# RWKV pairs of a hybrid block: triangular inverses in three Horner steps of four blocks, Gram and low-rank products on 64 array rows

## The chip, the cores and the metric

The kernel runs on one core of a Trainium2 chip. The metric is the device time of the whole program in microseconds (us), start to end. TensorE (PE) multiplies, VectorE (DVE), ScalarE (ACT) and GpSimd (POOL) compute elementwise, SyncE (SP) issues most of the transfers. The engines run their own instruction streams and meet through semaphores.

## The reference

One layer: an RWKV-7 branch and a Mamba-2 branch on the same normalized input, gated and summed, then a mixture of experts, then a final norm. 512 tokens, width 1024, float32. The change is inside the RWKV-7 recurrence, which runs per head of 64 columns (16 heads):

```python
def _wkv7(r, decay, k, v, a_vec, b_vec):
    '''RWKV-7 generalized delta rule, all (B, S, H, N):
    S_t = S_{t-1} (diag(w_t) + a_t b_t^T) + v_t k_t^T ;  y_t = S_t r_t'''
...
    def step(state, inp):
        r_t, w_t, k_t, v_t, a_t, b_t = inp
        sa = jnp.einsum('bhvk,bhk->bhv', state, a_t)
        state = (state * w_t[:, :, None, :] + sa[..., None] * b_t[:, :, None, :]
                 + v_t[..., None] * k_t[:, :, None, :])
        return state, jnp.einsum('bhvk,bhk->bhv', state, r_t)
...
    w = -jax.nn.softplus(-(w0 + jnp.tanh(w_lo) @ w_decay2)) - 0.5
    a = jax.nn.sigmoid(a0 + a_lo @ w_iclr2)
    g = jax.nn.sigmoid(g_lo) @ w_gate2
```

## The kernel before

**Stages.** After a set-up (norm, transposes, masks, the first projections) the program works through 8 *pairs* (two RWKV heads, 128 columns, each pair all 512 tokens as 4 token tiles of 128), then 4 Mamba groups, then the merge of the branches, then the experts. Seven pairs come from a loop body with `more=True`, which also prepares the next pair; the eighth has `more=False`. Every engine's order is the order of the code, with waits on counted semaphores; nothing is scheduled by a tool.

**One pair on TensorE.** Token-major transposes of b, k (L1432), the projection of the next pair's r (`next_projection`, 8 products of 128x128 by 128x512), transposes of v, a bonus product, then:

- the *Gram products* (8 of 128x128 by 128x512): for each token tile j, b and k against `ar`, which holds four forms of a and r, each zeroed outside one head, so that one product over all 128 array rows gives both heads apart. GpSimd makes `ar` (L492, four products per pair). They go round four PSUM banks (`GRAM_BANKS`), and VectorE takes each out under a triangular mask into `gb` or `gk` (L1001);
- the next pair's second projection;
- the *triangular inverses*: 8 matrices of 128x128 (4 tiles, 2 heads), held in two halves q of four (`gi`), doubled in block size in 6 levels. A level is: transpose `gi` (L1464), copy it out as `hi` (DVE L1011), multiply the off-diagonal blocks `bm` with it, copy out as `xt` (ACT L684), multiply with `gi`, and add into `gi` (DVE L1020). `bm` is `gb` times the mask of the level, by GpSimd (L504);
- the state recurrence over the 4 tiles (L1031 to L1048 on VectorE) mixed with half the third projection, the gate's low-rank product, the rest of the projection, and at the pair's end the transposes of the normalized head output (L1541), which wait for VectorE's head norm (L1055 to L1067).

**Work of the next pair in the gaps.** Between the levels VectorE does the next pair's elementwise terms: `shift_rk` (L938), `exponents` (L948, L949, L951), `scaled_k` (L956), `inverse_norm` (L960, L961), `unit_kk` (L965, L966); in the head norm `decayed_ar` (L971, L973) and `decayed_bk` (L978, L979). TensorE puts the decay and rate low-rank products and the norm product `kk_norm` (one 128x512 product each) into levels 1, 2 and 3. ScalarE evaluates their functions behind its `xt` copies.

```python
for lv in range(1, LEVELS + 1):          # VectorE
    for q in range(2):
        dve.wait_ge(g_mm, c * 12 + 2 * (lv - 1) + q + 1)
        V.tensor_tensor(gi[:, q * 512:(q + 1) * 512], gi[:, q * 512:(q + 1) * 512], bk[5 + q], ALU.add
                        ).then_inc(g_ready, 1)
    if lv < LEVELS:
        copy_h(lv)
        if more and lv > 1:
            [exponents, scaled_k, inverse_norm, unit_kk][lv - 2](c + 1, link)
```

Every float32 product shows as two MATMUL instructions in the trace, a transpose as one.

Of the kernel before, what the change touches and what calls it, by code (L numbers as in the profile page):

```python
# [43 lines left out]
LEVELS = 6  # L44


def hybrid_block_kernel(nc, a, out):

    ctx = ExitStack()
    with ctx:  # L50
# [31 lines left out]
        level_mask = [kc(P) for _ in range(LEVELS + 1)]  # L82
# [27 lines left out]
        def w_cols(mat, kt0, col):  # L110
# [13 lines left out]
        eq_blocks = [ks(P) for _ in range(LEVELS + 2)]  # L124
# [7 lines left out]
        lw_w = kr(D_MODEL)  # L132
        lw_a = kr(D_MODEL)
# [8 lines left out]
        a_t, r_t, b_t, k_t = kr(SEQ), kr(SEQ), kr(SEQ), kr(SEQ)  # L142
        ar = kr(TILES * 4 * P).rearrange("p (j f t) -> p j f t", j=TILES, f=4)
# [4 lines left out]
        lora_c = [kr(P) for _ in range(3)]  # L148
        y_c, y_sq, y_3 = kr(SEQ), kr(SEQ), kr(SEQ)
        km = taker(ymT_t)  # L150
        gb = km(TILES * 512).rearrange("p (j f t) -> p j f t", j=TILES, f=4)
        gk = km(TILES * 512).rearrange("p (j f t) -> p j f t", j=TILES, f=4)
        bm = [km(8 * P).rearrange("p (j f t) -> p j f t", j=TILES, f=2) for _ in range(2)]
        xt, gi, hi = km(8 * P), km(8 * P), kr(8 * P)
        lev8 = [m.unsqueeze(1).unsqueeze(1).broadcast_to([P, TILES, 2, P]) for m in level_mask]
        ident8 = ident.unsqueeze(1).unsqueeze(1).broadcast_to([P, TILES, 2, P])
        gi4 = gi.rearrange("p (j f t) -> p j f t", j=TILES, f=2)
# [85 lines left out]
        (nrm_ready, kscale_ready, centered, exps_ready, ar_ready, bonus_mm, bonus_ready, tok_tr) = (  # L243
            sem(n) for n in "nrm_ready kscale_ready centered exps_ready ar_ready bonus_mm bonus_ready tok_tr".split())
        (tok_ready, gram_mm, gram_ready, bm_ready, g_ready, h_ready, h_tr, xt_mm) = (
            sem(n) for n in "tok_ready gram_mm gram_ready bm_ready g_ready h_ready h_tr xt_mm".split())
        (xt_ready, g_mm, x1_mm, x1_ready, u_mm, u_ready, d_mm, s_ready) = (
            sem(n) for n in "xt_ready g_mm x1_mm x1_ready u_mm u_ready d_mm s_ready".split())
# [73 lines left out]
        def _(sp):  # L322
# [26 lines left out]
            sp.dma_start(lw_w[0:DECAY_LORA], a["w_decay2"][0]).then_inc(lora_in, 16)  # L349
            sp.dma_start(lw_a[DECAY_LORA:P], a["w_iclr2"][0]).then_inc(lora_in, 16)  # L350
# [109 lines left out]
        def _(pool):  # L460
            link = chain(pool, pool_step, 0)
# [10 lines left out]
            link(nc.gpsimd.memset(lw_w[DECAY_LORA:P], 0.0))  # L472
            link(nc.gpsimd.memset(lw_a[0:DECAY_LORA], 0.0))


            def low_rank_columns(i, n):
                nc.gpsimd.tensor_copy(lora_c[i], [lw_w, lw_a, lw_g][i][:, bass.ds(n * P, P)]).then_inc(lorac_ready, 1)
# [8 lines left out]
            def pair(c, more):  # L486

                pool.wait_ge(terms, c * 6 + 4)
                for f, src in enumerate([a_t, r_t]):
                    for h in range(2):  # L490
                        own = head_ones[:, h * RWKV_HEAD:h * RWKV_HEAD + 1]
                        nc.gpsimd.tensor_tensor(ar[:, :, 2 * f + h, :], src.rearrange("p (j t) -> p j t", j=TILES),  # L492
                                                own.unsqueeze(2).broadcast_to([P, TILES, P]), ALU.mult).then_inc(ar_ready, 1)
                if more:
                    low_rank_columns(0, c + 1)
                    low_rank_columns(1, c + 1)

                pool.wait_ge(ginit_ready, c + 1)
                m4 = gb[:, :, 0:2, :]
                for lv in range(1, LEVELS + 1):  # L500
                    if lv >= 3:

                        pool.wait_ge(xt_mm, c * 12 + 2 * (lv - 2))
                    nc.gpsimd.tensor_tensor(bm[lv % 2], m4, lev8[lv], ALU.mult).then_inc(bm_ready, 1)  # L504
                    if lv == 2:
                        low_rank_columns(2, c)
                if more:
                    products(c + 1)
# [5 lines left out]
            pool.wait_ge(pool_step, 2)  # L514
            low_rank_columns(0, 0)
            low_rank_columns(1, 0)
# [83 lines left out]
        def _(act):  # L600
# [71 lines left out]
            def pair(c, more):  # L672
# [7 lines left out]

                for lv in range(1, LEVELS + 1):
                    for q in range(2):
                        act.wait_ge(xt_mm, c * 12 + 2 * (lv - 1) + q + 1)
                        nc.scalar.activation(xt[:, q * 512:(q + 1) * 512], bk[3 + q], ACT.Copy).then_inc(xt_ready, 1)  # L684
                    if more and lv <= 4:
                        [decay_gate, rate_and_squares, norms, decays][lv - 1](c + 1)
# [148 lines left out]
        def _(dve):  # L835
# [51 lines left out]
            for n in range(1, LEVELS + 2):  # L887
# [7 lines left out]
            for n in range(LEVELS + 1):  # L895
                link(V.tensor_tensor(eq_tmp, eq_blocks[n + 1], eq_blocks[n], ALU.subtract))
                link(V.tensor_tensor(level_mask[n], eq_tmp, tri2[:, 0:P], ALU.mult))
# [83 lines left out]
            def pair(c, base, more):  # L981
# [14 lines left out]
                t4 = tri2.rearrange("p (k t) -> p k t", k=2).unsqueeze(2).broadcast_to([P, 2, 2, P])  # L996
                for n in range(8):
                    j, of_k = n // 2, n % 2
                    dst = (gk if of_k else gb)[:, j].rearrange("p (k h) t -> p k h t", k=2)
                    dve.wait_ge(gram_mm, c * 8 + n + 1)  # L1000
                    V.tensor_tensor(dst, bk[GRAM_BANKS[n % 4]].rearrange("p (k h t) -> p k h t", k=2, h=2), t4, ALU.mult  # L1001
                                    ).then_inc(gram_ready, 1)

                dve.wait_ge(gram_ready, c * 8 + 8)
                link(V.tensor_tensor(bm[0], gb[:, :, 0:2, :], lev8[0], ALU.mult))
                done(dve, V.tensor_tensor(gi4, bm[0], ident8, ALU.add), ginit_ready, c + 1)  # L1006

                def copy_h(lv):
                    for q in range(2):
                        dve.wait_ge(h_tr, c * 12 + 2 * lv + q + 1)  # L1010
                        V.tensor_copy(hi[:, q * 512:(q + 1) * 512], bk[3 + q]).then_inc(h_ready, 1)  # L1011

                copy_h(0)
                if more:
                    shift_rk(c + 1, link)

                for lv in range(1, LEVELS + 1):
                    for q in range(2):
                        dve.wait_ge(g_mm, c * 12 + 2 * (lv - 1) + q + 1)
                        V.tensor_tensor(gi[:, q * 512:(q + 1) * 512], gi[:, q * 512:(q + 1) * 512], bk[5 + q], ALU.add  # L1020
                                        ).then_inc(g_ready, 1)
                    if lv < LEVELS:
                        copy_h(lv)
                        if more and lv > 1:
                            [exponents, scaled_k, inverse_norm, unit_kk][lv - 2](c + 1, link)
# [339 lines left out]
        def _(pe):  # L1365
# [49 lines left out]
            def decay_lora(n):  # L1415

                mm(bk[7], lora_c[0], lo_wa, True, True).then_inc(lora_mm, 1)

            def rate_lora(n):
                pe.wait_ge(shifted, n * 3 + 1)  # L1420
                mm(bk[0], lora_c[1], lo_wa, True, True).then_inc(lora_mm, 1)
# [7 lines left out]
            def pair(c, more):  # L1429
# [18 lines left out]
                pe.wait_ge(ar_ready, c * 4 + 4)  # L1448
                pe.wait_ge(tok_ready, c * 3 + 3)
                for n in range(8):  # L1450
                    j, of_k = n // 2, n % 2
# [14 lines left out]

                for q in range(2):
                    transpose_g(q)
                pe.wait_ge(bonus_ready, c + 1)
                for lv in range(1, LEVELS + 1):  # L1470
                    pe.wait_ge(bm_ready, c * LEVELS + lv)
                    for q in range(2):
                        pe.wait_ge(h_ready, c * 12 + 2 * (lv - 1) + q + 1)
                        for k in range(4):
                            b_blk = bm[lv % 2][:, 2 * q + k // 2, k % 2, :]
                            last = mm(bk[3 + q][:, k * P:(k + 1) * P], b_blk, hi[:, q * 512 + k * P:q * 512 + (k + 1) * P], k == 0, k == 3)
                        last.then_inc(xt_mm, 1)
                    if more:

                        if lv == 1:  # L1480
                            pe.wait_ge(lorac_ready, c * 3 + 4)
                            decay_lora(c + 1)
                        elif lv == 2:
                            rate_lora(c + 1)
                        elif lv == 3:
                            kk_norm(c + 1)
                    for q in range(2):
                        pe.wait_ge(xt_ready, c * 12 + 2 * (lv - 1) + q + 1)
                        for k in range(4):
                            o = q * 512 + k * P  # L1490
# [319 lines left out]
```

## Time and profile before

| what | value |
|---|---|
| device time, median of 3 runs | 2106.62 us (2105.05 to 2107.2) |
| profiled execution, its span | 2106.8 us |
| PE busy | 1921.4 us, 91% of the span |
| DVE / ACT / POOL busy | 748.2 / 448.1 / 296.3 us |
| pairs, about 80 to 746 us: PE / DVE busy | 614.6 / 382.6 us of 666 |
| granted TensorE clock there | 0.98 of full speed |
| DMA share there / in the last 956 us | 0.11 / 0.71 |
| a middle pair, L1541 to L1541 (411.03 to 495.26 us) | 84.2 us |

The span of the profiled execution lies within the three timed runs, so sums made in the trace can be set against the median without a correction. Starts are microseconds from the start of the span. In a timeline, a row is a run of like instructions on one engine; the bracket says how long the engine had been idle before and whose instruction ended that. A MATMUL's shown length is longer than the step to the next one, as they are pipelined, so what a product costs is read from the starts of rows, not from their lengths.

### The profile page before, as it was taken

What the parts mean: (1) busy time and instruction counts of PE and PEld (TensorE: products, weight loads), DVE (VectorE), ACT (ScalarE), POOL (GpSimd) and SP (SyncE); (2) the same over time, 40 slices, a digit from 0 to 9 for tenths busy, and PEclk for the clock granted to TensorE, in tenths of its full rate; (3) what the DMA queues carried; (4) which work ended last, traced back from release to release, by engine and by line L of the source; (5) the groups of instructions that cost most, each with busy time, mean ns of one, the idle gap of its engine ahead of it and who ended that gap; (6) DMA issues with size and microseconds to landing.
All of it is one profiled execution on the core that took longest, in us unless ns stands there. A gap on an engine that the chain in (4) does not pass through costs nothing.

```text
span 2106.8 us, 20927 instructions
## 1 busy us (share of the span) xinstructions
PE 1921.4 (91%) x7840; PEld 1083.7 (51%) x7840; DVE 748.2 (36%) x1229; ACT 448.1 (21%) x660; POOL 296.3 (14%) x241
## 2 busy tenths in 40 slices
PE   6898999899899989999969999995799999999993
PEld 3375675665766744444434444443455555555551
DVE  6566565564655437565460000013000000000003
ACT  4233233332331133423320000001111111111111
POOL 0223232232231201112110000001000000000001
PEclk9999999999999999999989999997788888888886
DMA  3202202101000042231402232533599999999994
GB/s 115 91 11 80 70 10 80 60 20 30 10 20 20 1 130 90 60 101 48 120 21 70 79 80 71 208 103 159 199 371 374 373 375 373 369 374 381 374 370 140
DMA packets 144188, 317.60 MB, mean 151 GB/s; under 512 B 8986, under 2 KB 117756, under 8 KB 131356
## 3 DMA queue, kind: packets, MB, share of 16 engines
q1 hardware_dynamic: 136524, 291.41, 39.2%
q0 software_dynamic: 7584, 25.70, 3.4%
q8 instruction: 20, 0.33, 0.1%
q14 instruction: 12, 0.10, 0.0%
q10 hardware_dynamic: 48, 0.07, 0.0%
HBM read 289.30 MB, written 27.85 MB: 151 GB/s over the span
## 4 chain that ended last, share of the span: by engine, by line
PE 81%; DVE 12%; issue 2%; ACT 2%; DMA 2%; POOL 1%; DVEq 0%; SPq 0%; POOLq 0%; ACTq 0%
PE bank L1369 78%; DVE ymT L1020 2%; PE bank L1464 1%; PE bank L1432 1%; DVE arena L951 1%; DVE arena L979 1%; DVE arena L1011 1%; DVE arena L1191 0%; DVE arena L1067 0%; DMA ring<-in_w_in 0%; DVE arena L1128 0%; DVE arena L1125 0%; DVE arena L948 0%; DVE ygT L1346 0%; DVE arena L1102 0%
## 5 line engine op out<-in xcount | busy, mean ns | idle before, releaser
L1369 PE MATMUL bank<-hT,ring 128*128 128x512 f32 x1312 | 593.6, 604 | 8.2 <-DMA ring<-in_w_in 5.4
L1369 PE MATMUL bank<-arena,ymT 128*64 128x512 f32 (+2 forms) x2816 | 563.6, 498 | 11.9 <-DVE ymT L1020 6.2
L1369 PEld LDWEIGHTS bank<-arena,ymT 128*64 128x64 f32 (+1 forms) x2816 | 273.2, 173 | 280.8 <-issue 253.4
L1369 PEld LDWEIGHTS bank<-hT,ring 128*128 128x128 f32 x1312 | 248.7, 194 | 302.6 <-issue 293.1
L1369 PE MATMUL bank<-arena 128*64 128x128 f32 (+2 forms) x1016 | 235.2, 411 | 21.9 <-DVE arena L1136 12.3
L1369 PE MATMUL bank<-const,ymT 64*128 64x64 f32 x768 | 190.0, 412 | 27.9 <-DMA ymT<-xs_d 25.8
L1369 PEld LDWEIGHTS bank<-const,ymT 64*128 64x128 f32 x768 | 183.9, 329 | 54.2 <-DMA ymT<-xs_d 26.1
L1330 DVE COPY ymT<-bank 64x512 f32<-64x512 f32 x32 | 22.2, 693 | 513.5 <-PE bank L1369 513.5
L1369 PEld LDWEIGHTS bank<-arena 128*128 128x128 f32 (+1 forms) x1016 | 127.1, 179 | 121.9 <-issue 76.4
L504 POOL TENSOR_TENSOR ymT<-ymT,const 128x1024 f32<-128x1024 f32 x48 | 115.2, 2407 | 274.8 <-DVE ymT L1006 164.1
L1369 PE MATMUL bank<-ymT,ring 128*128 128x512 f32 x256 | 111.2, 592 | 0.0
L819 ACT ACTIVATE ymT<-bank 64x512 f32<-64x512 f32 x32 | 18.9, 590 | 378.3 <-PE bank L1369 378.3
L1369 PEld LDWEIGHTS bank<-ymT 128*128 128x128 f32 x768 | 91.1, 191 | 10.0 <-issue 10.0
L1369 PE MATMUL bank<-ymT 128*128 128x128 f32 x768 | 95.1, 277 | 0.0
L1213 DVE TENSOR_TENSOR arena<-arena,bank 128x512 f32<-128x512 f32 x8 | 5.5, 687 | 252.2 <-PE bank L1369 252.2
L1020 DVE TENSOR_TENSOR ymT<-ymT,bank 128x512 f32<-128x512 f32 x96 | 65.3, 686 | 71.2 <-PE bank L1369 69.7
L684 ACT ACTIVATE ymT<-bank 128x512 f32<-128x512 f32 x96 | 57.3, 597 | 152.2 <-PE bank L1369 152.2
L578 POOL DMA_DIRECT2D xs_d<-ymT x32 | 16.9, 529 | 461.6 <-DVE ymT L1330 461.6
L1369 PEld LDWEIGHTS bank<-ymT,ring 128*128 128x128 f32 x256 | 48.6, 190 | 61.2 <-issue 61.2
L1011 DVE COPY arena<-bank 128x512 f32<-128x512 f32 x96 | 64.7, 687 | 38.9 <-PE bank L1464 34.7
L1464 PE MATMUL bank<-const,ymT 128*128 128x128 f32 x384 | 60.4, 284 | 17.3 <-DVE ymT L1020 17.3
L532 POOL TENSOR_TENSOR arena<-arena 128x1024 f32<-128x1024 f32 x12 | 28.0, 2347 | 277.6 <-ACT arena L728 184.3
(290 smaller groups left out, 1391.7 us busy)
## 6 DMA issues: line engine op xcount, KB each, us to landing
arena<-in_w_e SPq DMA_DIRECT2D x96, 2048.0 KB, 14.1
ring<-in_w_in SPq DMA_DIRECT2D x82, 512.0 KB, 3.9
xs_d<-ygT SPq DMA_DIRECT2D x25, 512.0 KB, 6.2
ymT<-xs_d POOLq DMA_DIRECT2D x34, 256.0 KB, 9.6
arena<-acs_d SPq DMA_DIRECT2D x4, 2048.0 KB, 7.2
ring<-in_w_mamba_o SPq DMA_DIRECT2D x16, 512.0 KB, 3.7
xs_d<-ymT POOLq DMA_DIRECT2D x32, 256.0 KB, 7.9
ring<-in_w_rwkv_o SPq DMA_DIRECT2D x8, 512.0 KB, 3.9
```

The source lines that it names most:

```text
L504: nc.gpsimd.tensor_tensor(bm[lv % 2], m4, lev8[lv], ALU.mult).then_inc(bm_ready, 1)
L532: nc.gpsimd.tensor_tensor(c_sb[j % 2], e_bc[:, :, j * P:(j + 1) * P], xbcT[:, 5, j * P:(j + 1) * P].unsqueeze(1).broadcast_to([P, 8, P]), ...
L684: nc.scalar.activation(xt[:, q * 512:(q + 1) * 512], bk[3 + q], ACT.Copy).then_inc(xt_ready, 1)
L819: nc.scalar.activation(y_out[u][:, 0:512], bk[4][0:BLOCK, :], ACT.Copy).then_inc(ycopy_a, 1)
L951: V.tensor_tensor(cp, cc, sigw, ALU.subtract).then_inc(centered, 1)
L979: V.tensor_tensor(k_t, k2, e_b, ALU.mult).then_inc(terms, 1)
L1011: V.tensor_copy(hi[:, q * 512:(q + 1) * 512], bk[3 + q]).then_inc(h_ready, 1)
L1020: V.tensor_tensor(gi[:, q * 512:(q + 1) * 512], gi[:, q * 512:(q + 1) * 512], bk[5 + q], ALU.add).then_inc(g_ready, 1)
L1330: V.tensor_copy(y_out[u][:, 512:1024], bk[5][BLOCK:P, :]).then_inc(ycopy_b, 1)
L1369: return T.matmul(dst, lhsT, rhs, start=start, stop=stop, skip_group_check=True)
L1432: last = T.transpose(bk[b][:, j * P:(j + 1) * P], src[:, j * P:(j + 1) * P], ident)
L1464: last = T.transpose(bk[3 + q][:, k * P:(k + 1) * P], gi[:, o:o + P], ident)
```

## The change

- **Inverses.** The 6 doublings become 3 steps (`STEPS`), each growing the blocks fourfold (2 to 8 to 32 to 128). A step transposes `gi`, multiplies the off-diagonal part of all four blocks with it (`nt`, taken out by ScalarE), and then applies three Horner products: z1 = G + N G, z2 = G + N z1, G = G + N z2 (`horner` on TensorE, `sums` on VectorE, which add PSUM to `gi`). Per pair that is 96 products of 128x128 as before (3 x 4 x 8 for 6 x 2 x 8) and 24 transposes for 48. VectorE's copies and sums stay 24 of 128x512; GpSimd's mask products become 3 for 6, and wait for the last Gram copy (`gram_ready`), not for `gi`.
- **Next pair's work** moves: `shift_rk` stays in the first step; `scaled_k` stands ahead of the sums of the second step and `exponents` behind its first sums; `inverse_norm` ahead of the sums of the third and `unit_kk` behind its first sums. Both low-rank products stand in the first step, `kk_norm` between the transposes and the first product of the second.
- **Gram.** a and r of both heads lie side by side; each head is multiplied on its own 64 array rows (partitions 0 to 63, 64 to 127), 256 columns at a time, the two heads into different banks. 16 products of 64 rows by 256 columns for 8 of 128 rows by 512. GpSimd's four `ar` products are gone.
- **Low rank.** The decay and rate products use 64 rows each, with one copy on GpSimd for two, and no memsets of the unused halves.
- **Set-up.** 4 masks for 7: 6 VectorE operations fewer (L896, L897).

```diff
-LEVELS = 6
+STEPS = 3
...
-                for f, src in enumerate([a_t, r_t]):
-                    for h in range(2):
-                        own = head_ones[:, h * RWKV_HEAD:h * RWKV_HEAD + 1]
-                        nc.gpsimd.tensor_tensor(ar[:, :, 2 * f + h, :], src.rearrange("p (j t) -> p j t", j=TILES),
-                                                own.unsqueeze(2).broadcast_to([P, TILES, P]), ALU.mult).then_inc(ar_ready, 1)
                 if more:
                     low_rank_columns(0, c + 1)
-                    low_rank_columns(1, c + 1)
-
-                pool.wait_ge(ginit_ready, c + 1)
+
+                pool.wait_ge(gram_ready, c * 8 + 8)
...
+                def sums(s, r):
                     for q in range(2):
...
+                        half = slice(q * 512, (q + 1) * 512)
+                        dve.wait_ge(z_mm, c * 18 + s * 6 + r * 2 + q + 1)
+                        V.tensor_tensor([z1, z2, gi][r][:, half], gi[:, half], bk[[5, 3, 5][r] + q], ALU.add).then_inc(z_sum, 1)
+
+                for s in range(STEPS):
+                    copy_h(s)
+                    if more:
+                        if s == 0:
+                            shift_rk(c + 1, link)
+                        elif s == 1:
+                            scaled_k(c + 1, link)
+                        else:
+                            inverse_norm(c + 1, link)
+                    sums(s, 0)
+                    if more and s == 1:
+                        exponents(c + 1, link)
+                    if more and s == 2:
+                        unit_kk(c + 1, link)
+                    sums(s, 1)
+                    sums(s, 2)
...
-                for n in range(8):
-                    j, of_k = n // 2, n % 2
-                    if n >= 4:
-                        pe.wait_ge(gram_ready, c * 8 + n - 3)
-                    mm(bk[GRAM_BANKS[n % 4]], (k_t if of_k else b_t)[:, j * P:(j + 1) * P],
-                       ar[:, j].rearrange("p f t -> p (f t)"), True, True).then_inc(gram_mm, 1)
+                for j in range(TILES):
+                    tj = slice(j * P, (j + 1) * P)
+                    if j >= 2:
+                        pe.wait_ge(gram_ready, c * 8 + 2 * j - 2)
+                    for of_k in range(2):
+                        for h in range(2):
+                            own = slice(h * RWKV_HEAD, (h + 1) * RWKV_HEAD)
+                            last = mm(bk[GRAM_BANKS[(2 * j + h) % 4]][:, of_k * 256:(of_k + 1) * 256],
+                                      (k_t if of_k else b_t)[own, tj], ar[own, :, tj], of_k == 0, of_k == 1)
+                            if of_k:
+                                last.then_inc(gram_mm, 1)
...
+                def horner(s, r):
+                    for q in range(2):
+                        if r == 0:
+                            pe.wait_ge(nt_ready, c * 6 + 2 * s + q + 1)
+                        else:
+                            pe.wait_ge(z_sum, c * 18 + s * 6 + (r - 1) * 2 + q + 1)
+                        for k in range(4):
+                            o = q * 512 + k * P
+                            last = mm(bk[[5, 3, 5][r] + q][:, k * P:(k + 1) * P], nt[:, o:o + P], [gi, z1, z2][r][:, o:o + P], k == 0, k == 3)
+                        last.then_inc(z_mm, 1)
...
+                    if more and s == 0:
+                        pe.wait_ge(lorac_ready, c * 2 + 2)
+                        loras(c + 1)
+                    for r in range(3):
+                        horner(s, r)
```

On TensorE, the Gram products of a pair before, behind the bonus product (`arena` holds b, k and `ar`):

```order
L1369 MATMUL bank<-arena 128x512 [waits tok_ready,ar_ready]
L1369 MATMUL bank<-arena 128x512 x3
...
L1369 MATMUL bank<-arena 128x512 [waits gram_ready]
...
L1369 MATMUL bank<-hT,ring 128x512 [waits w_loaded1]
L1369 MATMUL bank<-hT,ring 128x512 x7
```

and with the change:

```order
L1375 MATMUL bank<-arena 128x256 [waits tok_ready]
L1375 MATMUL bank<-arena 128x256 x7
...
L1375 MATMUL bank<-arena 128x256 [waits gram_ready]
L1375 MATMUL bank<-arena 128x256 x3
...
L1375 MATMUL bank<-hT,ring 128x512 [waits w_loaded1]
L1375 MATMUL bank<-hT,ring 128x512 x7
```

The wait for GpSimd's `ar` is gone; of the waits for a freed bank, two are left for four, each for two copies.

On VectorE, the next pair's exponents before, in the gap behind the copies of the transposed inverse (L1011) and ahead of the sums of level 3 (L1020):

```order
L1011 COPY arena<-bank 128x512 [waits h_tr]
...
L1011 COPY arena<-bank 128x512 [waits h_tr]
L948 SCALAR_TENSOR_TENSOR arena<-const,arena 128x512 [waits lora_read]
...
L949 TENSOR_TENSOR arena<-arena 128x512 [waits dve_step]
...
L951 TENSOR_TENSOR arena<-arena 128x512 [waits dve_step]
L1020 TENSOR_TENSOR ymT<-ymT,bank 128x512 [waits g_mm] x2
```

and with the change, in the second step (L1014 are the sums, L954 is `scaled_k`, L946 to L949 the exponents):

```order
L954 TENSOR_TENSOR arena<-arena 128x512 [waits kscale_ready]
...
L1014 TENSOR_TENSOR arena<-ymT,bank 128x512 [waits z_mm]
...
L1014 TENSOR_TENSOR arena<-ymT,bank 128x512 [waits z_mm]
L946 SCALAR_TENSOR_TENSOR arena<-const,arena 128x512 [waits lora_read]
...
L947 TENSOR_TENSOR arena<-arena 128x512 [waits dve_step]
...
L949 TENSOR_TENSOR arena<-arena 128x512 [waits dve_step]
...
L1014 TENSOR_TENSOR arena<-ymT,bank 128x512 [waits z_mm]
```

The exponents now stand between two pairs of sums that follow each other directly on TensorE; `unit_kk` stands so in the third step.

## Rows read from the trace of the kernel before

**Rows 1.** Waits of TensorE from 80 to 746 us: total us, times, longest.

```profile
PE bank L1541 <- DVE arena L1067: 23.2, 8, 3.3
```

**Rows 2.** Timeline of a middle pair, TensorE: start us, length, instructions, idle before.

```profile
411.03 1.09 PE L1541 MATMUL bank<-const,arena 128*128 128x128 f32 x4 [3.29 <-DVE arena L1067]
...
422.62 8.05 PE L1369 MATMUL bank<-arena 128*128 128x512 f32 x18
430.50 7.03 PE L1369 MATMUL bank<-hT,ring 128*128 128x512 f32 x16
437.37 1.04 PE L1464 MATMUL bank<-const,ymT 128*128 128x128 f32 x8
438.75 2.05 PE L1369 MATMUL bank<-arena,ymT 128*128 128x128 f32 x16 [0.35 <-DVE arena L1011]
440.64 1.02 PE L1369 MATMUL bank<-arena 128*128 128x512 f32 x2
441.50 1.95 PE L1369 MATMUL bank<-ymT 128*128 128x128 f32 x16
...
456.96 1.25 PE L1464 MATMUL bank<-const,ymT 128*128 128x128 f32 x8 [1.36 <-DVE ymT L1020]
...
473.64 0.66 PE L1369 MATMUL bank<-arena,ymT 128*128 128x64 f32 x4 [0.78 <-DVE ymT L1020]
```

**Rows 3.** The same pair's VectorE and GpSimd, levels 1 to 6.

```profile
424.89 1.35 DVE L1001 TENSOR_TENSOR ymT<-bank,const 128x512 f32<-128x512 f32 x2
...
442.60 0.69 DVE L1020 TENSOR_TENSOR ymT<-ymT,bank 128x512 f32<-128x512 f32 x1 [1.98 <-PE bank L1369]
...
451.61 1.22 DVE L948 TENSOR_TENSOR_SCAN arena<-const,arena 128x512 f32<-128x512 f32 x1
453.04 2.72 POOL L504 TENSOR_TENSOR ymT<-ymT,const 128x1024 f32<-128x1024 f32 x1 [3.72 <-PE bank L1369]
453.59 2.72 DVE L951 TENSOR_TENSOR arena<-arena 128x512 f32<-128x512 f32 x1
469.66 1.74 DVE L965 RECIPROCAL arena<-arena 128x256 f32<-128x256 f32 x1
```

**Rows 4.** The head norm ahead of L1541, VectorE and GpSimd.

```profile
406.33 5.45 POOL L492 TENSOR_TENSOR arena<-arena,const 128x512 f32<-128x512 f32 x4 [17.08 <-DVE arena L973]
406.88 0.52 DVE L1062 TENSOR_SCALAR const<-const 128x8 f32<-128x8 f32 x1
...
407.92 1.52 DVE L979 TENSOR_TENSOR arena<-arena 128x512 f32<-128x512 f32 x1
409.59 1.30 DVE L1067 TENSOR_TENSOR arena<-arena,const 128x512 f32<-128x512 f32 x1
```

**Rows 5.** Between the Gram products and the levels, VectorE and GpSimd.

```profile
431.43 1.22 DVE L1005 TENSOR_TENSOR ymT<-ymT,const 128x1024 f32<-128x1024 f32 x1
...
433.99 4.65 POOL L504 TENSOR_TENSOR ymT<-ymT,const 128x1024 f32<-128x1024 f32 x2 [21.74 <-DVE ymT L1006]
```

**Rows 6.** The last pair, `more=False`, TensorE.

```profile
687.31 1.04 PE L1464 MATMUL bank<-const,ymT 128*128 128x128 f32 x8
...
720.21 0.66 PE L1369 MATMUL bank<-arena,ymT 128*128 128x64 f32 x4 [0.78 <-DVE ymT L1020]
```

**Rows 7.** Products on a part of the array: Mamba outputs, then the experts.

```profile
816.32 5.43 PE L1369 MATMUL bank<-hT,ring 128*128 128x512 f32 x12
821.68 2.02 PE L1369 MATMUL bank<-arena 128*64 128x128 f32 x32
...
1518.14 5.93 PE L1369 MATMUL bank<-const,ymT 64*128 64x64 f32 x24
```

**Rows 8.** Set-up: groups of 38 to 43.5 us, then two starts on the timeline.

```profile
L896 DVE TENSOR_TENSOR arena<-arena 128x128 f32<-128x128 f32 x7 | 2.0, 293 | 0.2
...
44.42 0.74 DVE L906 TENSOR_SCALAR arena<-bank,const 32x512 f32<-32x512 f32 x1
46.18 0.61 ACT L625 ACTIVATE arena<-arena 32x512 f32<-32x512 f32 x1
```

More of the change, by code:

```diff
@@ L81, in hybrid_block_kernel @@
         neg_tri = kc(P)
-        level_mask = [kc(P) for _ in range(LEVELS + 1)]
+        pair_mask = kc(P)
+        step_mask = [kc(P) for _ in range(STEPS)]
         not_start = kc(SEQ)
@@ L123, in hybrid_block_kernel @@
         col_f, col_sh = ks(1), ks(1)
-        eq_blocks = [ks(P) for _ in range(LEVELS + 2)]
+        eq_blocks = [ks(P) for _ in range(8)]
         idx_i = ctx.enter_context(nc.sbuf_tensor("idx_i", [P, 2 * (P + 1)], I32))
@@ L131, in hybrid_block_kernel @@
         kr = taker(arena)
-        lw_w = kr(D_MODEL)
-        lw_a = kr(D_MODEL)
+        lw_wa = kr(D_MODEL)
+        z1 = kr(8 * P)
         lw_g = kr(D_MODEL)
@@ L679, in pair @@
                     scale_rk(c + 1)
-                for lv in range(1, LEVELS + 1):
+                for s in range(STEPS):
                     for q in range(2):
[L683 to L686, printed above, removed]
+                        act.wait_ge(nt_mm, c * 6 + 2 * s + q + 1)
+                        nc.scalar.activation(nt[:, q * 512:(q + 1) * 512], bk[3 + q], ACT.Copy).then_inc(nt_ready, 1)
+                    if more and s == 0:
+                        decay_gate(c + 1)
+                        rate_and_squares(c + 1)
+                    if more and s == 1:
+                        norms(c + 1)
+                        decays(c + 1)
                 act.wait_ge(f_ready, c + 1)
@@ L886, in _ @@
             sh = idx_i[:, P + 1:2 * (P + 1)]
-            for n in range(1, LEVELS + 2):
+            for n in range(1, 8):
                 link(V.tensor_scalar(sh, idx_i[:, 0:P + 1], n, None, ALU.logical_shift_right))
@@ L894, in _ @@
             link(V.tensor_copy(ones, eq_blocks[7]))
-            for n in range(LEVELS + 1):
-                link(V.tensor_tensor(eq_tmp, eq_blocks[n + 1], eq_blocks[n], ALU.subtract))
-                link(V.tensor_tensor(level_mask[n], eq_tmp, tri2[:, 0:P], ALU.mult))
+            for mask, n, far in [(pair_mask, 0, 1)] + [(step_mask[s], 2 * s + 1, 2 * s + 3) for s in range(STEPS)]:
+                link(V.tensor_tensor(eq_tmp, eq_blocks[far], eq_blocks[n], ALU.subtract))
+                link(V.tensor_tensor(mask, eq_tmp, tri2[:, 0:P], ALU.mult))
             for i, dst in enumerate([lo_wa, lo_g]):
@@ new lines, in pair @@
+                for s in range(STEPS):
+                    copy_h(s)
[7 more added lines that the diff above has]
+                    sums(s, 0)
+                    if more and s == 1:
+                        exponents(c + 1, link)
[3 more added lines that the diff above has]
+                    sums(s, 2)
@@ L1531, in pair @@
                     last.then_inc(y_mm, 1)
-                pe.wait_ge(lorac_ready, c * 3 + (5 if more else 3))
-                mm(bk[3], lora_c[2], lo_g, True, True).then_inc(lora_mm, 1)
+                pe.wait_ge(lorac_ready, c * 2 + (3 if more else 2))
+                mm(bk[3], lora_g, lo_g, True, True).then_inc(lora_mm, 1)
                 next_projection(c, 2, more, range(TILES, KT))
```

126 lines of the change are left out of this document (49 added, 77 removed).

## The prediction

> **What bounds the kernel now.** First the busy shares: TensorE is busy for 91% of the span, and in the pairs for 614.6 of 666 us (table above), so look there at what TensorE executes and where it waits. The waits give one large group: each of the seven pairs that prepare a next one ends in 3.3 us of waiting for VectorE's head norm [rows 1, 2]. Then the timeline of one middle pair, 84.2 us between two starts of L1541: Gram products and the bonus product from 422.62 to 430.50, a projection to 437.37, the six levels to 473.64 (36.27 us) [rows 2]. The reader is to see that in the levels TensorE is nearly gapless: 16 instructions of 128x128 products step on in 1.89 us (438.75 to 440.64), a 512-column product of two instructions in 0.86 (440.64 to 441.50), and one real stall, 1.36 us, where the exponents make the sums late [rows 2, 3]. The last pair has the same levels without fillers, 32.90 us [rows 6]. The change touches only the pairs and the set-up; all behind them keeps its length and moves with their end.
>
> **Inverses, middle pair.** The products stay: 12 groups of 1.89 us, 22.7. What is left of the 36.27 us before is 2.6 for three fillers, 1.36 stall, 0.78 last wait [rows 2] and 8.9 for six rounds of transposes and copies, so 1.48 a round. Three rounds go: minus 4.4. Does a Horner product wait for its sum? Before, a product that started at 441.50 had its half added from 442.60 to 443.29 [rows 2, 3], 1.79 us after the start; TensorE needs 1.89 for two halves, so the sum of a half is there just as TensorE has finished the other half. I take a hand-off as hidden and allow 0.4 us a pair for first instructions that are caught with their weights unloaded (0.35 was idle at a true wait, 438.75, of which a part recurs).
>
> The cover for the next pair's elementwise work is what shrinks. Before, it had the whole gap from the copies to the sums (two groups of products); now `exponents` and `unit_kk` stand between sums that follow at 1.89 us, of which the sums take 1.4. Count from the start of a step's first Horner product: its second half is summed by 2.7. Exponents are 1.22 for the scan [rows 3] and two of 0.69 (a 128x512 operation, as the sum) with gaps, 2.65 in all, so until 5.35; the next sum ends at 5.95 and the third product starts at 6.05 in place of 3.8: a stall of 2.3 us. `unit_kk` is 1.74 [rows 3] and 0.69, 2.5 in all: a stall of 2.2. L951's 2.72 us [rows 3] is not taken over: it ran at that length because GpSimd's mask product held it up (453.04 + 2.72 = 455.76, and L951 ends 0.55 later), and no mask product is left at that place. So the one stall of 1.36 becomes 4.5: plus 3.1. `kk_norm` now partly fills a round's wait for copies: minus 0.2. The two low-rank products took 1.72; on two halves of the array at once 0.86, plus entering and leaving that mode.
>
> For that mode the trace has Mamba's outputs, which use half the *columns*: 32 instructions of 128 columns in 2.02 us, 0.06 each, where full-array ones take 0.12; entering costs 0.2 us (12 projections of 0.43 from 816.32 end at 821.47, and the next starts at 821.68) [rows 7]. The tiling page of the Trainium skill (TensorEngine Tiling (Array Packing), Key Properties) says that a change of tiling mode drains TensorE while a change of tile does not; the gap of 0.2 us agrees, and by page and row alike the price is two such gaps per group of products. So low rank is 1.2 for 1.72: minus 0.5.
>
> Sum for the levels: -4.4 + 0.4 + 3.1 - 0.2 - 0.5 = -1.6 us in each of seven pairs. Last pair: no fillers, no stalls; 32.90 - 0.78 - 22.7 leaves 9.4, 1.57 a round, so minus 4.7 plus 0.4: -4.3.
>
> **Gram.** Before, 18 instructions in 7.88 us [rows 2], 16 of them Gram: 7.0, from 423.5. Rows of the array are not split anywhere in this trace; bounds are half (as columns, [rows 7]) and the whole 7.0. I take half, since it is the same array and the columns show it: 0.86 us a token tile. Then VectorE sets the pace: its first copy starts at 424.89 whatever TensorE does (the bonus product is ahead of it), two copies take 1.35 [rows 3]. Tile 2 waits for two copies, 426.3; tile 3 for four, 427.65, and ends at 428.5, with leaving the mode 428.7 in place of 430.5: -1.8 in eight pairs. The last copy ends at 430.3 in place of 431.4, so `gi` starts earlier too.
>
> **Who is late next.** `gram_ready` now frees both VectorE's mask product (1.22) and GpSimd's (4.65 for two) [rows 5]. They cannot run together, as L951 showed. I take it that VectorE starts first, since the last copy that both wait for is its own. Then: VectorE to 431.5, GpSimd to 433.9, VectorE's second to 435.1; the projection that covers it ends at 428.7 + 6.87 = 435.6. Hidden, with 0.5 us to spare.
>
> **Head norm.** GpSimd's four `ar` products run from 406.33 for 5.45 us [rows 4], under the very chain TensorE waits for. L979 takes 1.52 and L1067 1.30 where their shape takes 0.69, and L1062, 8 columns, 0.52, for which I put 0.2 (an estimate). With `ar` gone: 0.83 + 0.61 + 0.3 = 1.7 us off a wait of 3.29, all on the path: -1.7 in seven pairs. (The Trainium skill, SBUF — State Buffer, "Who interferes with whom", has it that a VectorE operation with two SBUF inputs and a GpSimd one exclude each other for a whole instruction; these rows agree.)
>
> **Set-up.** Six operations of 0.32 fewer, 1.95 [rows 8], but L906 (44.42) waits for a product of TensorE, not for masks; only ScalarE's chain ahead of L625 comes earlier, until L906's end, 45.16 for 46.18: -1.0. The same L979 collision ahead of the first pair: -0.8. POOL's memsets and low-rank copies run while nothing waits for them: 0. The ring's transfers (DMA busy for 0.11) are loaded a pair ahead: 0.
>
> **Sum.** 7 x (1.6 + 1.8 + 1.7) = 35.7; last pair 4.3 + 1.8 = 6.1; set-up 1.8: 43.6 us off 2106.8: **2063 us**. The median stands 0.2 from the profiled run.
>
> **Rivals.**
> - *Row halves do not overlap.* Nothing shows that they do; the nearest rows with 64 rows are the experts' products, 24 instructions of only 64 columns in 5.93 us, 0.247 each [rows 7], as if bound by loading weights (strided there). Then Gram is 32 x 0.215 = 6.9 to 32 x 0.247 = 7.9 us: 8 x 1.8 to 8 x 2.7 lost, and 7 x 0.7 at low rank: 2082 to 2090.
> - *GpSimd gets in first* at `gram_ready`: 2.33 + 1.22 + 2.33 + 1.22 from 430.3 ends at 437.4, 1.8 late in eight pairs: 2078. For it: both wait on the same event. Against: VectorE counts it up itself. The rule on the page just named (whoever starts first keeps the pair of ports) allows either.
> - *Horner hand-offs show.* 0.1 us of slack is thin; with 0.3 more at each of 12 half hand-offs a pair, 29 us lost: 2092.
> - *Slower than before*: each change of row half drains the array. An instruction of 512 columns is 0.59 long and steps by 0.43 [rows 2], so one of 256 would need 0.38 plus a weight load, about 0.5: Gram 16 us for 7, +9 in place of -1.8, low rank 2.8 for 1.2: 8 x 10.8 + 7 x 1.6 = 98 lost: 2160. It decides from 0.33 us an instruction, where the 43.6 are used up. Against: columns pay at entry only.
> - *The change does nothing*: excluded for GpSimd's products and the transposes, they are gone.
>
> **How the numbers follow.** Forecast 0.60 (its own range 2052 to 2072: 1.2 us more or less in each pair, as if each of the two new stalls were off by 0.6), GpSimd first 0.12, no overlap 0.14, hand-offs 0.07, draining 0.05, faster than 2052 0.02. The range 2052 to 2084 holds the first two and half of the third. A kernel of this kind tells a change from 0.2%, 4 us. Faster: all but the draining case and a piece of the unforeseen, 0.92; same 0.02; slower 0.06.
>
> **What would show it.** Right: Gram instructions in pairs that start together, the projection from L1375 about 6 us behind the bonus product; L1067's counterpart at 0.69 and 1.6 us of wait at the pair's end; two stalls of about 2.3 us in front of the third Horner product of steps two and three; none at the transposes behind the second projection; a pair of about 79.1 us, the last one's inverses 28.6. Wrong: single starts at 0.215 or more in the Gram products, idle time ahead of each Horner half, or `gi` later than the projection.

## The result: 2072 us for 2107, and the profile after

| what | before | after |
|---|---|---|
| median of the runs | 2106.91 us (2105.05 to 2112.42, 4 runs) | 2072.25 us (2069.61 to 2079.39, 4 runs) |
| ratio | | 0.983, 95% interval 0.9806 to 0.9853 |
| profiled span | 2106.8 us | 2072.5 us |
| pairs: granted TensorE clock | 0.98 | 0.95 |

The change saves 34.7 us. The forecast was 43.6 off, 2063 us; the measured time lies in its range of 2052 to 2084, just past the upper end of the forecast's own 2052 to 2072, and 9 us are missing from the saving.

The waits of TensorE in the pairs of the changed kernel (total us, times, longest), for [rows 1]:

```profile
PE bank L1375 <- DVE arena L1014: 28.3, 14, 2.0
PE bank L1552 <- DVE arena L1073: 10.8, 8, 1.5
```

The wait at the pair's end (L1552, before L1541) has come down from 3.3 to 1.5 us, 1.6 forecast. The new group is 2.0 us, twice in each of seven pairs: the two stalls that the forecast placed (2.3 and 2.2 us). No other Horner product is in it. The same middle pair as in [rows 2], TensorE:

```profile
403.47 2.95 PE L1375 MATMUL bank<-arena 128*128 128x512 f32 x18
407.07 2.33 PE L1375 MATMUL bank<-arena 64*128 64x256 f32 x16 [0.65 <-DVE ymT L998]
409.33 7.13 PE L1375 MATMUL bank<-hT,ring 128*128 128x512 f32 x16
416.30 1.04 PE L1472 MATMUL bank<-const,ymT 128*128 128x128 f32 x8
...
432.47 2.05 PE L1375 MATMUL bank<-arena,ymT 128*128 128x128 f32 x16
436.54 3.50 PE L1375 MATMUL bank<-arena,ymT 128*128 128x128 f32 x16 [2.02 <-DVE arena L1014]
439.84 0.83 PE L1472 MATMUL bank<-const,ymT 128*128 128x128 f32 x4
...
449.33 2.72 PE L1375 MATMUL bank<-arena,ymT 128*128 128x128 f32 x16 [2.04 <-DVE arena L1014]
452.82 1.11 PE L1375 MATMUL bank<-arena,ymT 128*128 128x64 f32 x4 [0.78 <-DVE ymT L1014]
...
474.85 0.63 PE L1552 MATMUL bank<-const,arena 128*128 128x128 f32 x4 [1.52 <-DVE arena L1073]
```

Read the starts. Gram is done 5.86 us after the bonus product starts (403.47 to 409.33, before 7.88). But the inverses take 36.52 us (416.30 to 452.82), no less than the 36.27 before. And look at the group at 436.54, behind the first stall: the next row starts 3.3 us later (439.84), where 16 such instructions stepped on in 1.89 before [rows 2]. The stretches of the pair with their granted clock show it (us; busy us and count of each engine; the column behind POOL is the granted TensorE clock):

```profile
434.50:436.54 2.04, 0.02 (x1) 0.00 (x1) 2.01 (x4) 0.70 (x3) 0.00 (x0) 1.00 0.00 0
436.87:440.29 3.42, 3.42 (x19) 3.42 (x18) 1.11 (x3) 0.82 (x3) 0.00 (x0) 0.50 0.00 0
440.29:450.53 10.24, 8.04 (x65) 7.33 (x64) 8.90 (x12) 1.20 (x2) 1.27 (x1) 1.00 0.00 0
450.53:457.35 6.82, 6.04 (x24) 5.04 (x23) 1.95 (x4) 0.00 (x0) 0.00 (x0) 0.50 0.00 0
457.35:474.85 17.50, 15.95 (x92) 11.35 (x90) 9.00 (x23) 3.41 (x6) 0.29 (x1) 1.00 0.01 3
```

Behind each stall of this pair TensorE is granted 0.50, the lower of its two levels (1.2 GHz), for 3.4 and 6.8 us. The pairs differ: in four of the six middle ones the clock fell behind the second stall alone, and over the seven the slow stretches of a pair add up to between 3 and 17 us. Before, the same had happened at another place, behind the 3.3 us wait at the pair's end:

```profile
411.03:417.02 5.99, 5.99 (x16) 3.94 (x17) 2.21 (x4) 3.72 (x5) 1.22 (x3) 0.50 1.05 418
417.02:495.26 78.24, 71.30 (x404) 50.59 (x402) 47.05 (x73) 22.07 (x34) 21.88 (x13) 1.00 0.08 24
```

Over all pairs, 80 us to the start of the Mamba groups, before and after:

```profile
80.00:746.00 666.00, 614.59 (x3354) 433.42 (x3354) 382.62 (x607) 194.79 (x298) 178.80 (x115) 0.98 0.11 36
```

```profile
80.00:719.00 639.00, 576.23 (x3288) 424.17 (x3286) 373.38 (x612) 167.43 (x253) 93.56 (x52) 0.95 0.12 40
```

The means are rounded; the slow stretches themselves add up to 33 us before and 69 after in these windows. Beyond the pairs the instructions are the same: the first Mamba group comes after the same wait for weights in both, and from there to the end it is 1355 us before and 1353 after, 2 us for which no cause is shown.

### The profile page after: what moved, and what is told of

Same layout as the page of the kernel before. It is cut to its first block, busy times and chain, and to the rows that moved or that the text cites. A ratio compares the mean times of both kernels' runs of the same rounds, so it can differ in the third digit from the quotient of the medians.

```text
span 2072.5 us, 20686 instructions
## 1 busy us (share of the span) xinstructions
PE 1879.0 (91%) x7776; PEld 1071.0 (52%) x7776; DVE 730.8 (35%) x1223; ACT 418.7 (20%) x612; POOL 207.1 (10%) x175
## 4 chain that ended last, share of the span: by engine, by line
PE 81%; DVE 12%; issue 3%; DMA 2%; ACT 2%; POOL 1%; DVEq 0%; SPq 0%; POOLq 0%; ACTq 0%
PE bank L1375 79%; DVE ymT L998 1%; DVE ymT L1014 1%; DVE arena L1134 1%; PE bank L1472 1%; DVE arena L963 1%; PE bank L1436 1%; DVE arena L1014 1%; DVE arena L1197 0%; DVE arena L1176 0%; DMA ring<-in_w_in 0%; DVE arena L1133 0%; DVE arena L1131 0%; DVE arena L946 0%; DMA arena<-in_x 0%
## 5 line engine op out<-in xcount | busy, mean ns | idle before, releaser
L1375 PE MATMUL bank<-arena,ymT 128*64 128x512 f32 (+2 forms) x3200 | 630.5, 481 | 38.8 <-DVE arena L1014 28.3
L1375 PEld LDWEIGHTS bank<-arena,ymT 128*128 128x128 f32 (+1 forms) x3200 | 336.7, 183 | 311.4 <-issue 256.5
L1375 PE MATMUL bank<-arena 128*64 128x128 f32 (+4 forms) x1144 | 204.1, 382 | 27.9 <-DVE arena L1142 12.3
L1375 PEld LDWEIGHTS bank<-arena 128*64 128x64 f32 (+2 forms) x1144 | 124.1, 177 | 112.8 <-issue 43.7
L500 POOL TENSOR_TENSOR ymT<-ymT,const 128x1024 f32<-128x1024 f32 x24 | 72.2, 3020 | 190.4 <-DVE ymT L998 173.3
L1014 DVE TENSOR_TENSOR arena<-ymT,bank 128x512 f32<-128x512 f32 x96 | 64.7, 686 | 52.3 <-PE bank L1375 50.8
L1108 DVE SCALAR_TENSOR_TENSOR arena<-bank,const,arena 128x511 f32<-128x511 f32 (+2 forms) x72 | 52.8, 747 | 35.6 <-ACT arena L718 33.4
L1375 PE MATMUL bank<-ygT,ring 128*128 128x512 f32 x128 | 57.7, 604 | 0.0
L678 ACT ACTIVATE ymT<-bank 128x512 f32<-128x512 f32 x48 | 28.7, 597 | 112.7 <-PE bank L1375 112.7
L1375 PE MATMUL bank<-ymT 128*128 128x128 f32 x384 | 48.5, 279 | 0.0
```

The costliest lines, as they stand in the source:

```text
L500: nc.gpsimd.tensor_tensor(bm[s % 2], m4, step8[s], ALU.mult).then_inc(bm_ready, 1)
L678: nc.scalar.activation(nt[:, q * 512:(q + 1) * 512], bk[3 + q], ACT.Copy).then_inc(nt_ready, 1)
L1014: V.tensor_tensor([z1, z2, gi][r][:, half], gi[:, half], bk[[5, 3, 5][r] + q], ALU.add).then_inc(z_sum, 1)
L1108: ins = V.scalar_tensor_tensor(x, bk[t % 4][:, 0:SEQ - k], cprm[:, 5 * t + 3 - k:5 * t + 4 - k], x, ALU.mult, ALU.add)
L1375: return T.matmul(dst, lhsT, rhs, start=start, stop=stop, skip_group_check=True)
```

## The experiments

Two theories of the missing 9 us: the idle time of the stalls costs clock behind it (theory), or the products are slower in their new form and a stall costs only its own length (rival). The middle pair's period is read from the start of the head norm's transposes to the next such start; there are six such periods. Ratios are to the kernel before, run again beside the experiments (2108.8 and 2108.9 us).

**e1_filled** puts work that nobody needs into the two stalls:

```diff
                 def horner(s, r):
+                    if more and s >= 1 and r == 2:
+                        pe.wait_ge(shifted, c * 3 + 5)
+                        for _ in range(2):
+                            mm(bk[1], ident, hT[:, 0, :], True, True)
```

> The changed kernel with two extra 128x128 by 128x512 products on TensorE (into a free bank, never read) ahead of the third Horner product of steps two and three, just where it waits 2.0 us for VectorE. They take 1.72 us at full clock, so no result comes earlier or later by them. Theory (idle time costs clock): the 9 us missing from the forecast are half-clock stretches of TensorE that follow the two 2.0 us stalls; with the stalls filled the granted clock in the pairs goes from 0.94 to 0.98 or more, a middle pair from about 80.2 to 76 to 77 us, the total from 2072 to about 2050 (2044 to 2058). Rival (the products themselves are slower in the new form, idle time costs only itself): period and total stay, 2070 to 2080.

Measured: 2046.72 us (ratio to before 0.971, 0.9694 to 0.9726). More work, 25.5 us less time. The six middle periods are 75.5 to 76.0 us, for 78.7 to 83.1 in the changed kernel. One pair, with its clock, and the same inverses and pair's end as above:

```profile
306.19:382.12 75.93, 71.44 (x418) 50.92 (x419) 47.11 (x77) 22.09 (x33) 12.08 (x7) 1.00 0.17 55
```

```profile
327.88 1.04 PE L1472 MATMUL bank<-const,ymT 128*128 128x128 f32 x8
...
345.94 1.88 PE L1375 MATMUL bank<-hT,const 128*128 128x512 f32 x4
348.13 2.05 PE L1375 MATMUL bank<-arena,ymT 128*128 128x128 f32 x16 [0.31 <-DVE arena L1014]
...
362.27 0.66 PE L1375 MATMUL bank<-arena,ymT 128*128 128x64 f32 x4 [0.78 <-DVE ymT L1014]
```

The four extra instructions stand at 345.94, VectorE's sum comes no earlier (0.31 us of idle are left), and the clock stays at 1.00. The inverses now take 34.39 us (327.88 to 362.27), for the 34.7 forecast. The theory holds and the rival falls: work added in the idle time, with nothing else changed, took the slow stretches away.

**e5_one_filled** fills only the stall of step two (`s == 1`).

> As e1_filled, with the two extra products in step two only; the 2.0 us stall in step three stays bare. If each stall costs its own half-clock stretch: halfway, 2058 to 2062. If one stall of 2.0 us a pair is little enough (as the 1.5 us wait at the pair's end is, behind which e1_filled shows no half-clock time): all of the gain, 2047 to 2050. If the first of the two is harmless and the second costs: 2068 or more.

Measured: 2060.12 us (0.9765, 0.9749 to 0.9782), halfway. But not as a stretch for each stall: the pairs differ, though each has the same bare 2.04 us in step three. Three pairs in a row:

```profile
234.85:310.73 75.88, 69.69 (x415) 50.32 (x415) 47.08 (x77) 22.09 (x33) 12.09 (x7) 1.00 0.17 55
310.73:391.01 80.28, 74.09 (x414) 54.06 (x415) 47.10 (x77) 22.08 (x33) 12.10 (x7) 0.94 0.16 52
391.01:466.89 75.88, 69.69 (x415) 50.32 (x415) 47.11 (x77) 22.09 (x33) 12.08 (x7) 1.00 0.17 55
```

The only difference is the clock, and it costs the middle one 4.40 us. Its slow stretch is 10.2 us long, so 0.43 us were lost for each:

```profile
364.70:374.90 10.20, 9.42 (x39) 8.09 (x38) 2.52 (x6) 0.40 (x1) 0.00 (x0) 0.50 0.00 0
```

The pairs that are hit in this trace are the first, the fourth and the seventh. Why these, by the same idle time, stays open.

**e7_before_filled** fills the wait at the pair's end of the kernel before with three products.

```diff
                 if more:
                     pe.wait_ge(nrm_ready, c + 2)
+                    for _ in range(3):
+                        mm(bk[4], ident, hT[:, 0, :], True, True)
```

> The kernel before with three extra 128x128 by 128x512 products on TensorE (into a free bank, never read) at the end of a pair, where it waits 3.3 us for VectorE; they take 2.6 us at full clock. Theory (idle time costs clock): the half-clock stretches behind that wait go (30 us of them in seven pairs), the total falls by 10 to 14 us, to about 2095, though work is added. Rival: 2107, or more by the added work.

Measured: 2097.39 us (0.995, 0.9934 to 0.9967), 11.4 us less with more work. Four periods are 81.3 to 81.4 us, where the kernel before has 81.5 to 84.2; two of the six are still 82.7 and 82.9. So the kernel before carried a clock loss as well, and its period at full clock is 81.3:

```profile
244.39:325.73 81.34, 77.08 (x424) 53.80 (x425) 49.28 (x77) 25.79 (x39) 23.11 (x16) 1.00 0.16 52
```

In the two slower periods the clock falls elsewhere, behind the stall at the exponents:

```profile
368.87 1.25 PE L1464 MATMUL bank<-const,ymT 128*128 128x128 f32 x8 [1.35 <-DVE ymT L1020]
370.31 3.58 PE L1369 MATMUL bank<-arena,ymT 128*128 128x128 f32 x16 [0.18 <-DVE arena L1011]
```

```profile
370.60:374.00 3.40, 3.40 (x18) 3.40 (x18) 0.85 (x2) 0.67 (x2) 0.03 (x1) 0.50 0.00 0
```

So a stall of 1.35 us can be followed by a slow stretch too. 81.3 to 75.9 is what the change is worth in a pair at full clock: 5.4 us, for which the forecast had 5.1.

**e3_gram_alone** is the kernel before with Gram and low-rank products on 64 rows (the diff's parts for them, doublings untouched).

> The kernel before with one part of the change: Gram and low-rank products on 64 array rows, without GpSimd's ar products; the six doublings stay. By the steps of the prediction: Gram 1.8, head norm 1.7, low rank 0.5 us a pair less, 30 us in all with the last pair, plus the half-clock time that followed the 3.3 us wait at the pair's end (about 1 us a pair): 2070 (2064 to 2078). Rival (most of the gain is from the inverses): 2090 or more.

Measured: 2064.41 us (0.9796, 0.9777 to 0.9815), at the lower edge of what was expected, and *faster than the whole change* (its runs, 2063.0 to 2068.1, all lie below those of the changed kernel, 2069.6 to 2079.4). Its periods are 77.0 to 77.4 us at a clock of 1.00. Its 1.36 us stall at the exponents and its 1.5 us wait at the pair's end cost no clock in this trace:

```profile
312.53:389.88 77.35, 71.48 (x434) 52.13 (x435) 46.97 (x77) 25.68 (x39) 17.48 (x10) 1.00 0.16 54
```

So the Horner steps as placed made the kernel 8 us slower than it would be without them.

**e4_pool_back** gives the changed kernel GpSimd's four products back, writing a tile that nothing reads:

```diff
                 pool.wait_ge(terms, c * 6 + 4)
+                pool.wait_ge(unused_done, c * 4 + 1)
+                for f, src in enumerate([a_t, r_t]):
+                    for h in range(2):
+                        own = head_ones[:, h * RWKV_HEAD:h * RWKV_HEAD + 1]
+                        nc.gpsimd.tensor_tensor(unused[:, (2 * f + h) * SEQ:(2 * f + h + 1) * SEQ].rearrange("p (j t) -> p j t", j=TILES),
...
```

> The changed kernel with GpSimd's four products of the old ar form put back at their old place, writing a tile that nothing reads. If they are what made VectorE's head norm late: the wait at the pair's end goes back from 1.5 to about 3.2 us, 1.7 us a pair, and the half-clock stretch behind it comes back too: 2072 to 2084 plus 3 to 10, so 2086 to 2095. If not (the head norm is short for another reason): the wait stays at 1.5 us and the total at 2072.

Measured: 2097.62 us (0.9946, 0.9927 to 0.9964), 25 us more than the changed kernel and over the 2086 to 2095 expected. The head norm's rows are back to those of [rows 4]:

```profile
408.53 5.45 POOL L497 TENSOR_TENSOR arena<-arena,const 128x512 f32<-128x512 f32 x4 [23.77 <-DVE arena L981]
408.98 0.61 DVE L1078 TENSOR_SCALAR const<-const 128x8 f32<-128x8 f32 x1
...
410.11 1.52 DVE L987 TENSOR_TENSOR arena<-arena 128x512 f32<-128x512 f32 x1
...
411.78 1.30 DVE L1083 TENSOR_TENSOR arena<-arena,const 128x512 f32<-128x512 f32 x1
413.22 1.09 PE L1562 MATMUL bank<-const,arena 128*128 128x128 f32 x4 [3.38 <-DVE arena L1083]
```

The wait is 3.38 us for 1.52, 1.9 us a pair or 13 in seven: GpSimd's products are the cause. Most of the other 12 us is clock, of which I had allowed 3 to 10 (the six middle periods are 19.8 us longer in all, 11.2 of them the wait): a pair has three idle gaps of 2 us and more now, and this one a mean clock of 0.91:

```profile
329.39:413.22 83.83, 74.05 (x410) 54.30 (x411) 48.96 (x77) 22.08 (x33) 17.48 (x12) 0.91 0.15 50
```

**e2_moved** removes the stalls in place of filling them: exponents into the gap ahead of the sums of step two, `scaled_k` and `unit_kk` between the small copies of the state recurrence.

```diff
+            def in_the_gap(i, n, link):
+                if i == 0:
+                    scaled_k(n, link)
+                elif i < 5:
+                    part = rnorm[:, (i + 3) * 64:(i + 4) * 64]
+                    ins = V.reciprocal(part, part)
...
+                elif i == 5:
+                    done(dve, V.tensor_tensor(kkr, kkr, rnorm, ALU.mult), terms, n * 6 + 2)
...
                         elif s == 1:
-                            scaled_k(c + 1, link)
+                            exponents(c + 1, link)
                         else:
                             inverse_norm(c + 1, link)
                     sums(s, 0)
-                    if more and s == 1:
-                        exponents(c + 1, link)
-                    if more and s == 2:
-                        unit_kk(c + 1, link)
                     sums(s, 1)
...
                     V.tensor_copy(x1, bk[3][:, 0:P]).then_inc(x1_ready, 1)
+                    if more:
+                        in_the_gap(2 * j, c + 1, link)
                     dve.wait_ge(u_mm, c * 4 + j + 1)
                     V.tensor_copy(u_sb, bk[4][:, 0:P]).then_inc(u_ready, 1)
+                    if more:
+                        in_the_gap(2 * j + 1, c + 1, link)
```

> The changed kernel with the next pair's work on VectorE placed anew: exponents ahead of the sums of step two, scaled_k and unit_kk (its reciprocal in four pieces of 64 columns) in the gaps of the state recurrence. Theory (idle time costs clock): both the 4 us of stalls a pair and the half-clock time behind them go, a middle pair is 72 to 74 us, the total 2022 (2015 to 2032). Rival (idle time costs only itself): 7 x 4.1 us go, 2043. Second rival: the pieces in the recurrence make its copies late, and what is gained in the steps is lost there, 2050 or more.

Measured: 2016.89 us (0.9564, 0.9547 to 0.958), 55 us less than the changed kernel. The period is 71.67 us, just under the 72 to 74 expected:

```profile
295.06:366.72 71.66, 67.73 (x410) 49.70 (x411) 47.64 (x80) 22.08 (x33) 12.08 (x7) 1.00 0.18 59
```

4.2 us less a pair than e1_filled is the stalls' own length; the rest of the gain over the changed kernel is clock. The pieces in the recurrence delay next to nothing: from its first product to the pair's end TensorE takes 19.92 us, for 19.85 in e1_filled. VectorE was idle there for 0.6 to 1.0 us at a time, and is still idle behind each piece:

```profile
347.71 0.68 DVE L954 TENSOR_TENSOR arena<-arena 128x512 f32<-128x512 f32 x1
348.62 0.29 DVE L1048 COPY arena<-bank 128x128 f32<-128x128 f32 x1 [0.23 <-PE bank L1386]
348.82 0.54 DVE L966 RECIPROCAL arena<-arena 128x64 f32<-128x64 f32 x1
349.75 0.60 DVE L1063 TENSOR_SCALAR arena<-bank,const 64x64 f32<-64x64 f32 x2 [0.39 <-PE bank L1386]
```

**e8_gram_split** gives the doublings the same care: e3_gram_alone with the last operation of the exponents (L951 before) moved from level 3 to level 4.

```diff
                             [exponents, scaled_k, inverse_norm, unit_kk][lv - 2](c + 1, link)
+                            if lv == 3:
+                                before_decay(c + 1, link)
```

> The kernel of e3_gram_alone (six doublings), with the last operation of the exponents moved from the gap of level 3 to that of level 4, so that its 1.36 us stall goes too: doublings with the next pair's work placed as well as in e2_moved. A middle pair goes from 77.35 to 76.0 us, the total from 2064 to 2055 (2052 to 2059). Against e2_moved, 2017, the difference is then what three Horner steps save over six doublings with nothing late in either: by the prediction's terms 4.0 us in seven pairs and 4.3 in the last, 32 us; 38 would say that a hand-off costs nothing and a round of transposes more than 1.48.

Measured: 2054.28 us (0.9746, 0.9729 to 0.9762). Its period is 75.95 us, that of e2_moved 71.67, the last pair 72.4 and 68.0. Three Horner steps are worth 4.3 us a pair over six doublings when neither has a stall left, and 4.4 in the last pair; the forecast's terms gave 4.0 and 4.3. The totals are 37 us apart, where these terms gave 32 and a free hand-off 38: 34 by seven and one pair, and most of the rest ahead of the pairs (53.75 us for 55.94 from the first projection to the first pair).

**e6_gapless** moves the next pair's transposes of b and k into what is left of the wait at the pair's end.

```diff
                 if more:
                     pe.wait_ge(nrm_ready, c + 2)
+                    pe.wait_ge(lora_read, c * 3 + 5)
+                    pe.wait_ge(terms, c * 6 + 12)
+                    token_major(b_t, 5)
+                    token_major(k_t, 3)
                 pe.wait_ge(head_norm, c * 3 + 3)
```

> The kernel of e2_moved, and TensorE does the next pair's transposes of b and k ahead of the head norm's transposes at the pair's end, in the 1.5 us it waits there. A middle pair goes from 71.67 to 70.2 us, the total from 2017 to 2006 (2003 to 2011). Rival: the head norm's results now come late for the next pair, 2014 or more.

Measured: 2010.97 us (0.9535, 0.9519 to 0.9551), the fastest version, at the upper edge of what was expected. A period is 70.63 us and not 70.2, as the transposes wait for VectorE themselves:

```profile
363.24 1.09 PE L1447 MATMUL bank<-const,arena 128*128 128x128 f32 x8 [0.59 <-DVE arena L988]
364.17 0.60 PE L1569 MATMUL bank<-const,arena 128*128 128x128 f32 x4
```

## Why the prediction missed 9 us

**The direction was right, and so, but for the set-up, were the parts as they come out at full clock.**

- *Gram*: 1.8 forecast, 2.0 measured (5.86 for 7.88 us). Halves of the rows overlap: two MATMULs start 7 ns apart (404.742, 404.749) and the next two 0.216 us later (404.958). VectorE's copies set the pace for tiles 2 and 3: 0.65 us of wait ahead of the row at 407.07, another short one inside it, and eight copies back to back, below. So those 16 MATMULs take 2.26 us, 0.14 each with a wait counted in. The rival without overlap (0.215 or more each) and the one with draining (0.33 or more) are out. Entry and exit cost about 0.1 us each (the first 64-row product starts 0.52 us behind the last of the bonus product's, for a step of 0.43). The Trainium skill (TensorEngine Tiling (Array Packing), Key Properties) says that a change of tiling mode drains TensorE and a change of tile does not; the trace agrees.
- *Who is late next*: VectorE did start first. Its first mask product runs at once, then the first of GpSimd's two holds up VectorE's second, in the forecast's order; it ends at 415.26, 1.0 us before TensorE wants it at 416.30:

```profile
405.74 4.98 DVE L998 TENSOR_TENSOR ymT<-bank,const 128x512 f32<-128x512 f32 x8
410.75 1.23 DVE L1002 TENSOR_TENSOR arena<-ymT,const 128x1024 f32<-128x1024 f32 x1
410.80 6.68 POOL L500 TENSOR_TENSOR ymT<-ymT,const 128x1024 f32<-128x1024 f32 x2 [18.69 <-DVE ymT L998]
412.01 3.25 DVE L1003 TENSOR_TENSOR ymT<-arena,const 128x1024 f32<-128x1024 f32 x1
```

- *Inverses*: 34.7 forecast, 34.4 at full clock (e1_filled), 28.5 for 28.6 in the last pair. The stalls are 2.0 and 2.0 for 2.3 and 2.2, and stand where they were put; ahead of the other Horner products TensorE has no wait worth a row, so the rival with hand-offs that show is out.
- *Head norm*: the wait fell by 1.8 us (3.29 to 1.52) for 1.7, and e4_pool_back shows GpSimd's products to be why.
- *Set-up*: -1.8 forecast. The two causes show: ScalarE's L619 (before, L625) follows VectorE's L904 (before, L906) by 0.77 us for 1.76, and L977 takes 0.77 for 1.52. From TensorE's first projection to the first pair it is 53.75 us for 56.52 (25.39 to 79.14, before 23.40 to 79.92), so -2.8. e4_pool_back, which has the collision at L979 again, takes 54.49 there: 0.7 for the 0.8 forecast. Of the other 2.0, 1.0 is the ScalarE part; the last 1.0 has no cause shown. Most of it doesn't reach the total, as the input came 2.0 us later in this run.

**The step that failed** is in the inverses: "So the one stall of 1.36 becomes 4.5: plus 3.1." A stall was priced at its own length, and the clock behind it at nothing, without a reason. The two stalls of 2.0 us also brought 3 to 17 us a pair at half clock, and e1_filled prices that at 25.5 us for the whole kernel, about half of what the change gained at full clock. The same omission had a second, opposite effect: the wait of 3.3 us at the old pair's end was also priced at its length, though 11 us of clock went with it (e7_before_filled), which came back when the wait became shorter. The table ahead of the forecast showed a clock of 0.98 in the pairs, and the pair that I worked in, 84.2 us, has 6 us at 0.50 right behind that wait; neither was read. So the changed middle pair is 75.9 us at full clock and 80.2 as it ran, for 79.1 forecast.

The terms close. At full clock the change is worth about 48 us (e7_before_filled's 2097.4 less 3 for its two slower pairs, against e1_filled's 2046.7), 4 more than forecast. The old kernel's clock loss, about 14 us (11.4 and these 3), came back, and 25.5 were lost anew: 48 + 14 - 25.5 = 36.5. Measured were 34.7, against a reference 1.9 us faster than the one that ran beside the experiments. That errors of 14 and 25.5 us had opposite signs, and left the total 9 us off and in the range, is luck.

## What to carry to other kernels

Price an idle gap of the matrix engine at its length plus the slow stretch behind it: look at the granted clock behind each gap, before and after. The stretch is not the same each time, so compare several rounds of a loop. When a dependent chain is shortened, the neighbour's work that lived in its gaps has to be placed again, or it undoes the gain: the same Horner steps lost 8 us with it in the wrong gaps (against e3_gram_alone) and won 37 with it in the right ones (e2_moved against e8_gram_split). And an engine far from the bound (GpSimd at 14%) can sit on the path through another engine's operations that it holds up.

## What the runs showed of the hardware

- Idle gaps of TensorE of 2.0 us, two in a pair, were followed by 3 to 17 us a pair at a granted clock of 0.50; one of 2.0 us a pair by 10 us in three pairs of seven (e5_one_filled); the wait of 3.3 us at the old pair's end went with 3.4 to 6.8 us at six of seven ends, the clock falling within the wait or up to 1 us behind it. A stall of 1.4 us and a wait of 1.5 us in each pair brought none in e3_gram_alone, but the same stall brought 3.4 us in two pairs of e7_before_filled. So the length of a gap alone doesn't decide; what else does stays open.
- The Trainium skill (TensorE: Matmul & The Clock Gate, "Why this matters for your kernels") warns of idle gaps between bursts of products. The trace agrees, with gaps of 2.0 us.
- A microsecond at half clock cost 0.43 us (4.40 us for 10.2), less than the half that a TensorE held up by nothing else would lose.
- float32 products on two halves of the array's rows, into different banks, run side by side: MATMULs of 256 columns come two in 0.216 us, where one of 512 columns on all rows takes 0.43.
